# Seven block products for eight in the feed-forward gate and up products of a two-layer encoder trunk

### What is the reference?

```python
def rms_norm(x, g):
    xf = x.astype(jnp.float32)
    y = xf * lax.rsqrt(jnp.mean(xf * xf, axis=-1, keepdims=True) + NORM_EPS)
    return (y * g.astype(jnp.float32)).astype(x.dtype)

def swiglu_ffn(x, w_gate, w_up, w_down):
    return (jax.nn.silu(x @ w_gate) * (x @ w_up)) @ w_down

def block(x, s0, i):
    h = swiglu_ffn(rms_norm(x, norm_pre[i, 0]), ffn_w_gate[i, 0], ffn_w_up[i, 0], ffn_w_down[i, 0])
    x = x + 0.5 * rms_norm(h, norm_post[i, 0])
    ...                                    # the token mixer
    h = swiglu_ffn(rms_norm(x, norm_pre[i, 2]), ffn_w_gate[i, 1], ffn_w_up[i, 1], ffn_w_down[i, 1])
    x = x + 0.5 * rms_norm(h, norm_post[i, 2])
    return x, st
```

### Which lines change?

For every later column block the two halves of the input width (k 0 to 3, k 4 to 7) of token tiles 0 and 1, and the two halves of the gate and up weights, are treated as a 2 x 2 product and made with seven block products (each four k steps, 12 matmuls) where there were eight. Token tile 2 keeps its four. So a block has 11 block products, 132 matmuls of 128 x 512, where it had 144.

It needs four sums of weight chunks for each block. `S_COL` (up upper half + up lower half) and `S_ALL` (gate upper half + `S_COL`) are made by VectorE; `S_FOUR` and `S_ROW` by GpSimd, in place in the raw buffers, after `S_ALL` has been split. Each of the four is rounded and split like a loaded chunk, so that a block rounds and splits nine chunks (seven for gate and up, two for down) where it had six. Loaded bytes stay as they were. Five sums and differences of input halves ("forms") are made once in each feed-forward part by GpSimd; outside the first part TensorE transposes them (four 128 x 128 transposes each), ScalarE rounds and VectorE splits them. Partial products are copied out by ScalarE (`hold`) and combined by VectorE (`gate_sum`, `up_difference`). The raw buffers grow from 2 to 5, two of which lie over other tiles of the boundary between parts, and chunk slots are no longer taken in turn.

```diff
-NRAW = 2
+NRAW = 5
+FORMS = 5
...
-    CHUNKS_OF = {"ffn": 4 + 3 * (FB - 2) + 2, ...
+    CHUNKS_OF = {"ffn": 4 + 9 * (FC - 1) + 2, ...
...
+    B11, B21, S_ALL, S_COL, S_ROW, S_FOUR, B22, DOWN = range(8)
...
         def _(sp):
+                    load_block(1, B11, gate, 0)
+                    load_block(1, B21, gate, 4)
+                    if b > 0:
+                        sp.wait_ge(y_mm, 6 * b)
...
+                    load_block(1, S_COL, up, 0)
+                    load_block(1, B22, up, 4)
+                    if b > 0:
+                        sp.wait_ge(f_mm, FORMS * f)
                     move(0, 0, NT, moved_in)
...
         def _(act):
                     for c in range(1, FC):
-                        for t in range(NT):
-                            silu(c, t)
+                        round_chunk(at + S_COL)
+                        hold(c, 1, banks[6], P1, held_p1)
+                        silu_of_sum(c)
+                        hold(c, 2, banks[6], P6, held_u2)
+                        round_chunk(at + S_ROW)
                         if c == 1:
+                            act.wait_ge(f_lo, FORMS * (f + 1))
                             hi_h(0)
-                        round_chunk(at + 4)
-                        round_chunk(at + 5)
-                        round_chunk(at + 6)
+                        round_chunk(at + S_FOUR)
+                        silu(c, 2, X2, banks[7])
+                        round_chunk(at + B22)
+                        hold(c, 3, banks[6], P7, held_u3)
+                        round_chunk(at + DOWN)
+                        silu(c, 1, P4, banks[6])
+                        round_chunk(at + DOWN + 1)
+                        round_chunk(at + DOWN + 2)
...
         def _(dve):
+            def sum_blocks(b, c, chunk):
...
+                    dve.tensor_tensor(raw_col[:, :], raw_col[:, :], raw_22[:, :], ALU.add).then_inc(w_sum, 1)
...
+                    dve.tensor_tensor(raw_all[:, :], raw_all[:, :], raw_col[:, :], ALU.add).then_inc(w_sum, 1)
...
+                        split_chunk(at + S_COL)
+                        gate_sum(c)
+                        split_chunk(at + S_ROW)
+                        if c == 1:
+                            lo_h(0)
+                        split_chunk(at + S_FOUR)
+                        split_chunk(at + B22)
+                        up_difference(c, 1, P5, held_u3)
+                        split_chunk(at + DOWN)
+                        split_chunk(at + DOWN + 1)
+                        up_difference(c, 0, P3, held_u2)
+                        gated_rows(b, c, 0, held_u2, ...)
+                        gated_rows(b, c, 1, held_u3, ...)
+                        dve.wait_ge(step_mm, step_at(f, c, Y2))
+                        gated_rows(b, c, 2, banks[6][:, :], ...)
+                        split_chunk(at + DOWN + 2)
                         if c < FC - 1:
+                            split_chunk(at + DOWN + 3)
+                            sum_blocks(b, c + 1, S_COL)
+                            sum_blocks(b, c + 1, S_ALL)
+                            split_chunk(at + DOWN + 4)
                             lo_h(c)
...
         def _(pool):
+                if kind == "ffn":
+                    forms(b)
+                    for c in range(1, FC):
+                        at = chunk0[b] + block_chunk(c, B11)
+                        pool.wait_ge(*split_done(at + S_ALL))
+                        pool.wait_ge(w_sum, sum_at(ffn_no[b], c, S_ALL))
+                        pool.tensor_tensor(raw1[:, :], raw1[:, :], raw0[:, :], ALU.add).then_inc(late_sum, 1)
+                        pool.wait_ge(late_sum, late_at(ffn_no[b], c, S_FOUR))
+                        pool.tensor_tensor(raw0[:, :], raw0[:, :], raw3[:, :], ALU.subtract).then_inc(late_sum, 1)
...
         def _(pe):
+                        if b > 0 and plan[b][0] == "ffn" and (blk, t, k) == (1, 2, 3):
+                            turn_form(b, 4)
...
+                        if c == 1:
+                            pe.wait_ge(f_lo, FORMS * (f + 1))
+                        else:
+                            pe.wait_ge(rows_prod, prod_at(f, c - 1, 2))
+                        product(at + B11, x_part(0, 0), sums_bank, True).then_inc(step_mm, 1)
+                        if c > 1:
+                            pe.wait_ge(u_diff, diff_at(f, c - 1, 2))
+                        product(at + B21, x_part(0, 1), other_bank, True).then_inc(step_mm, 1)
+                        pe.wait_ge(held, held_at(f, c, 1))
+                        product(at + S_ALL, form(2), sums_bank, False).then_inc(step_mm, 1)
+                        pe.wait_ge(g_sum, (FC - 1) * f + c)
+                        product(at + B11, x_part(2, 0), other_bank, True)
+                        product(at + B21, x_part(2, 1), other_bank, False).then_inc(step_mm, 1)
+                        pe.wait_ge(held, held_at(f, c, 2))
+                        product(at + S_COL, form(1), sums_bank, False).then_inc(step_mm, 1)
+                        pe.wait_ge(rows_silu, ALL * f + NT * c + 2)
+                        product(at + S_ROW, form(0), other_bank, True).then_inc(step_mm, 1)
+                        pe.wait_ge(held, held_at(f, c, 3))
+                        product(at + S_FOUR, x_part(1, 1), sums_bank, False).then_inc(step_mm, 1)
+                        pe.wait_ge(u_diff, diff_at(f, c, 1))
+                        product(at + B22, form(3), other_bank, False).then_inc(step_mm, 1)
+                        pe.wait_ge(rows_silu, ALL * f + NT * c + 3)
+                        product(at + S_COL, x_part(2, 0), sums_bank, True)
+                        product(at + B22, form(4), sums_bank, False).then_inc(step_mm, 1)
```

More of the change, by code:

```diff
@@ L58, in build_trunk, with block_chunk, step_at, sum_at @@
     LAST = len(plan)
-    BLK = NT * (FC - 1)
     ALL = NT * FC
-    def gate_chunk(c):
-        return 4 + 6 * (c - 1)
+    B11, B21, S_ALL, S_COL, S_ROW, S_FOUR, B22, DOWN = range(8)
+    def block_chunk(c, which):
+        return 4 + 9 * (c - 1) + which
     def down_chunk(i):
-        return gate_chunk(i // 2 + 1) + 4 + i % 2 if i < FB - 2 else gate_chunk(FC) + i - (FB - 2)
+        return block_chunk(i // 2 + 1, DOWN + i % 2) if i < FB - 2 else block_chunk(FC, i - (FB - 2))
+    P1, P2, P6, X2, P7, P5, P4, P3, Y2 = range(1, STEPS + 1)
+    def step_at(f, c, step):
+        return STEPS * ((FC - 1) * f + c - 1) + step
+    def sum_at(f, c, which):
+        return 2 * ((FC - 1) * f + c - 1) + (S_COL, S_ALL).index(which) + 1
+    def late_at(f, c, which):
+        return 2 * ((FC - 1) * f + c - 1) + (S_FOUR, S_ROW).index(which) + 1
+    def held_at(f, c, which):
+        return 3 * ((FC - 1) * f + c - 1) + which
+    def diff_at(f, c, which):
+        return 2 * ((FC - 1) * f + c - 1) + which
+    def prod_at(f, c, t):
+        return ALL * f + NT * c + t + 1
     def u_chunk(i):
@@ L164, in build_trunk @@
         piece_in = [sem(f"piece_in{i}") for i in range(8)]
-        piece_hi = [sem(f"piece_hi{i}") for i in range(8)]
-        piece_lo = [sem(f"piece_lo{i}") for i in range(8)]
+        piece_hi = sem("piece_hi")
+        piece_lo = sem("piece_lo")
         z_first = sem("z_first")
@@ L196, in build_trunk @@
         head_mm = sem("head_mm")
-        g_mm = sem("g_mm")
-        u_mm = sem("u_mm")
+        step_mm = sem("step_mm")
+        w_sum = sem("w_sum")
+        late_sum = sem("late_sum")
+        held = sem("held")
+        g_sum = sem("g_sum")
+        u_diff = sem("u_diff")
+        f_rows = sem("f_rows")
+        f_mm = sem("f_mm")
+        f_hi = sem("f_hi")
+        f_lo = sem("f_lo")
         rows_silu = sem("rows_silu")
@@ L312, in build_trunk, with z_of, form_rows, form_parts @@
         first_of_gla = [chunk0[b] for b, (kind, _, _) in enumerate(plan) if kind == "gla"]
+        def z_of(b, t):
+            return z_third if b > 0 and t == 2 and b < LAST and plan[b][0] == "ffn" else z[:, t % 2, :]
+        def form_rows(b):
+            if b == 0:
+                return [x_cols[:, t, 4 * h:4 * h + 4, :] for t in range(NT) for h in range(2)]
+            return [z_of(b, t)[:, half(h)] for t in range(NT) for h in range(2)]
+        FORM_IN = 3, 2, 0, 1, 5
+        def form_parts(i):
+            if i == FORMS - 1:
+                return xhi[:, 0:4, tokens(1)], xlo[:, 0:4, tokens(1)]
+            return fhi[:, i], flo[:, i]
         def filled(n):
@@ L325, in build_trunk @@
                 for c in range(1, FC):
-                    for i in range(2):
-                        rel[gate_chunk(c) + i] = g_mm, BLK * f + NT * c
-                        rel[gate_chunk(c) + 2 + i] = u_mm, BLK * f + NT * c
+                    for chunk, step in ((B11, X2), (B21, X2), (S_ALL, P6), (S_COL, Y2), (S_ROW, P5), (S_FOUR, P4), (B22, Y2)):
+                        rel[block_chunk(c, chunk)] = step_mm, step_at(f, c, step)
                 for i in range(FB - 3):
@@ L347, in build_trunk @@
             freed += [rel[n] for n in range(size)]
```

(120 more changed lines are left out.)

228 lines of the change are left out of this document (134 added, 94 removed).

### What does the profiler show before the change?

The page is one execution under the profiler, slowest core; times in us unless marked ns, Lnnn a source line. Parts: engine busy times, 40 slices in busy tenths (PEclk is TensorE's granted clock), DMA queues, the critical chain, the costliest instruction groups (busy, mean ns, idle before and its releaser), DMA issues.

```text
span 2084.2 us, 23626 instructions
## 1 busy us (share of the span) xinstructions
PE 2074.9 (100%) x9688; PEld 1738.4 (83%) x9688; DVE 965.1 (46%) x984; ACT 711.9 (34%) x790; POOL 156.6 (8%) x159
## 2 busy tenths in 40 slices
PE   9999999999999999999999999999999999999998
PEld 7888888898788888888888888888999888888887
DVE  6433344636654444436443343465644464433334
ACT  5322322454333322224322233343333343322232
POOL 0000000002200000000000000010544400000000
PEclk9999999999999999999999999999999999999999
DMA  6554444464445444435444444444434335444442
GB/s 206 170 174 136 136 138 156 125 196 147 146 123 191 136 145 151 155 121 162 140 161 140 142 159 153 157 144 153 164 119 134 136 105 168 148 150 161 137 136 86
DMA packets 188608, 307.90 MB, mean 148 GB/s; under 512 B 16419, under 2 KB 88355, under 8 KB 188374
## 3 DMA queue, kind: packets, MB, share of 16 engines
q1 hardware_dynamic: 181926, 291.68, 42.6%
q0 software_dynamic: 4016, 13.67, 2.1%
q10 hardware_dynamic: 2560, 1.05, 0.2%
HBM read 273.31 MB, written 7.86 MB: 135 GB/s over the span
## 4 chain that ended last, share of the span: by engine, by line
PE 98%; DMA 1%; issue 1%; POOL 0%; DVE 0%; ACT 0%; DVEq 0%; POOLq 0%; ACTq 0%
PE bank L1407 19%; PE bank L1406 19%; PE bank L1405 19%; PE bank L1466 10%; PE bank L1467 10%; PE bank L1468 10%; PE bank L1456 2%; PE bank L1458 2%; PE bank L1457 2%; PE bank L1704 1%; PE bank L1390 1%; DMA gla_state_sample<-s_sb 1%; PE bank L1417 0%; PE bank L1555 0%; PE bank L1556 0%
## 5 line engine op out<-in xcount | busy, mean ns | idle before, releaser
L828 DVE TENSOR_TENSOR wlo_sb<-raw_sb,whi_sb 128x2048 fp32r<-128x2048 f32 x243 | 550.6, 2276 | 530.4 <-ACT whi_sb L505 530.3
L1405 PE MATMUL bank<-whi_sb,xhi_sb 128*128 128x512 f32 x1704 | 663.8, 390 | 0.0
L1407 PE MATMUL bank<-whi_sb,xlo_sb 128*128 128x512 f32 x1704 | 663.0, 389 | 0.0
L1406 PE MATMUL bank<-wlo_sb,xhi_sb 128*128 128x512 f32 x1704 | 662.9, 389 | 0.0
L505 ACT ACTIVATE whi_sb<-raw_sb 128x2048 fp32r<-128x2048 f32 x243 | 456.7, 1905 | 542.2 <-PE bank L1407 355.4
L1407 PEld LDWEIGHTS bank<-whi_sb,xlo_sb 128*128 128x128 f32 x1704 | 319.9, 188 | 66.3
L1406 PEld LDWEIGHTS bank<-wlo_sb,xhi_sb 128*128 128x128 f32 x1704 | 319.9, 188 | 66.0
L1405 PEld LDWEIGHTS bank<-whi_sb,xhi_sb 128*128 128x128 f32 x1704 | 319.9, 188 | 66.0
L1466 PE MATMUL bank<-whi_sb,hhi_sb 128*128 128x512 f32 x768 | 299.0, 389 | 0.0
L1468 PE MATMUL bank<-whi_sb,hlo_sb 128*128 128x512 f32 x768 | 298.8, 389 | 0.0
L1467 PE MATMUL bank<-wlo_sb,hhi_sb 128*128 128x512 f32 x768 | 298.8, 389 | 0.0
(11 more groups left out here) (167 smaller groups left out, 1423.6 us busy)
## 6 DMA issues: line engine op xcount, KB each, us to landing
raw_sb<-ffn_w_up SPq DMA_DIRECT2D x64, 1024.0 KB, 5.6
raw_sb<-ffn_w_down SPq DMA_DIRECT2D x64, 1024.0 KB, 4.9
raw_sb<-ffn_w_gate SPq DMA_DIRECT2D x62, 1024.0 KB, 5.3
raw_sb<-sgu_w_in SPq DMA_DIRECT2D x24, 1024.0 KB, 5.0
moved_sb<-turned_sb SPq DMA_DIRECT2D x448, 48.0 KB, 2.0
raw_sb<-sgu_w_out SPq DMA_DIRECT2D x12, 1024.0 KB, 4.9
raw_sb<-gla_w_in SPq DMA_DIRECT2D x11, 1024.0 KB, 5.2
raw_sb<-gla_w_out SPq DMA_DIRECT2D x4, 1024.0 KB, 5.6
```

What stands on the lines that cost most here:

```text
L828: dve.tensor_tensor(wlo[:, n % NSLOT, filled(n)], raw[:, n % NRAW, filled(n)], whi[:, n % NSLOT, filled(n)].bitcast(F32), ALU.subtract).th ...
L1405: pe.matmul(out, xhi[:, k, tokens(t)], w_hi_part, start=k == 0, stop=False)
L1406: pe.matmul(out, xhi[:, k, tokens(t)], w_lo_part, start=False, stop=False)
L1407: mm = pe.matmul(out, xlo[:, k, tokens(t)], w_hi_part, start=False, stop=k == DK - 1)
```

### What were the times without the change?

| what | before |
|---|---|
| time, median of 3 | 2086.13 us |
| time of the profiled execution | not listed apart; the 3 runs took 2085.6 to 2086.25 us |
| span of the profiled execution | 2084.2 us |
| PE busy | 2074.9 us (100%), 9688 matmuls |
| PE weight loads | 1738.4 us (83%) |
| VectorE busy | 965.1 us (46%) |
| ScalarE busy | 711.9 us (34%) |
| GpSimd busy | 156.6 us (8%) |
| chain that ended last | PE 98%, DMA 1%, issue 1% |
| longest wait of PE for another engine | 2.0 us, one for VectorE |
| granted clock in all 40 slices | 9 tenths or more |

### What was expected?

The prediction took TensorE to bound the kernel: 2086 - 76 (fewer matmuls) + 8 (transposes) + 24 (first blocks) = 2042 us, with 2018 to 2072 us to hold it 8 times in 10 and 0.88 for faster.

### Did it help?

New time over old: 1.0841, so slower.

The changed kernel takes 2261.6 us, the median of 4 runs (2258.39 to 2264.18), beside 2086.19 us before: a ratio of 1.0841 (95% interval 1.0827 to 1.0854). The forecast was 2042 us.

A forecast was written before the change was run, and what follows sets the result against it.

The forecast's parts named there:

- VectorE's splits keep their length beside a busy GpSimd (2287 against 2276 ns): In steady blocks, VectorE's weight-chunk splits were claimed not to lengthen while GpSimd works: 2287 against 2276 ns.
- little waiting: In steady blocks, TensorE was expected to wait little; the forecast sum holds no term for it.
- GpSimd's own price: GpSimd's sum of 2048 elements in each block: some 5 us, two 10 us, scaled from 1.97 us for 768.
- a GpSimd at twice the price: Sums of 10 us, chunks 7 us late in 28 blocks, 190 us, near 2200 us; unlikely, 0.09 for any slower result.
- the price of another format: GpSimd's 1.88 us for 384 elements was set aside because that row writes another format than the sums.
- The saving: On TensorE: 336 matmuls fewer at 0.225 us, 76 us less; 60 added transposes at 0.14 us, 8 us more.
- the first block: Each part's first block lacks a down product to hide its preparation: 6 us a part, 24 us in all.

### Why was the prediction wrong?

**The main cause.** The change has GpSimd add 2048-column weight chunks, and while such an addition runs, a VectorE instruction with both inputs in SBUF does not get on. VectorE subtracts three times in a block to make the low part of the hidden rows, 0.69 us each alone; two of the three came to stand behind a GpSimd sum of 4.6 us and took 5.07 to 5.12 us. Behind them VectorE came too late with the gate sum, the addition of two partial products that frees a PSUM bank. TensorE waited 4.4 us for it in each of 24 steady blocks (106.1 us), and after one of these waits (215.3 to 219.7 us of the trace) it ran at 1.2 GHz for some 3 us. With the two sums on VectorE, behind the gate sum, the kernel took 2079.9 us instead of 2261.6: the choice of the engine cost 182 us (in the spans 114.6 us of TensorE's idle time and 68.6 us of slower matmuls). With the sums on GpSimd but the three subtractions moved out of their way it took 2099.1 us.

**The step that failed** was "VectorE's splits keep their length beside a busy GpSimd (2287 against 2276 ns)", from which the prediction took "little waiting" in steady blocks. What the runs showed in its place is the hold of 5.07 us on a 0.69 us subtraction, and 4.4 us of waiting in each steady block. The number for the splits was right and did not show what it was taken for. It was a mean of 28 splits in 230 us. Only eight of them met a computation of GpSimd, and seven of these had started first: they kept their 2.28 us, and it was GpSimd that was held. The trace of before had the answer in the spread of two other operations (duration min/median/max in ns), one of VectorE and one of GpSimd:

```profile
L1235 DVE TENSOR_TENSOR mixed_sb<-mixed_sb,u_act_sb x24: 545/549/2066, 1484.6 to 1662.1; 128x384 f32<-128x384 f32 x24
L1361 POOL TENSOR_TENSOR ulo_sb<-mixed_sb,uhi_sb x23: 1000/1022/2899, 1487.6 to 1662.8; 128x384 fp32r<-128x384 f32 x23
```

One VectorE instruction of one shape takes 0.55 us or up to 2.07 us: the longest (1484.55 to 1486.62 us) stands behind a GpSimd addition that ends at 1486.20. And one GpSimd instruction of one shape takes 1.0 us or up to 2.90 us: a long one starts at 1513.86 us, while a split of VectorE runs (1513.61 to 1515.89), and ends at 1516.76. A sum of 5 us was about to stand in a stretch where VectorE is needed at once.

The Trainium skill says this outright ("SBUF — State Buffer", section "Who interferes with whom"): a VectorE instruction with two SBUF inputs contends with a GpSimd instruction that reads SBUF, and the second to issue is blocked for the whole instruction, while one SBUF input outside the 2-port modes does not contend. This case's traces agree: 5.07 us for a subtraction of 0.69, a sum of 6.56 for 4.61 behind a running split, and a gate sum with a PSUM input at its 0.68 us beside a running sum.

**GpSimd's own price was right.** The prediction put 5 us on a sum; in the steady blocks they took 5.0 and 4.9 us behind VectorE's subtractions, and a sum that started first took 4.6 us. The Trainium skill ("GPSIMD Engine Reference", section "Elementwise — side-by-side cycle accounting") gives 4497 ns for such an add of 2048 float32 columns, close to the 4.61 us here. The weight chunks made of GpSimd's sums were in time, too: TensorE waited for none of them. The prediction also named a danger, a GpSimd at twice the price, whose late chunks would bring the kernel to 2200 us. That was the right engine with the wrong mechanism: not GpSimd's latency, but what it does to VectorE. Its price of 1.88 us for 384 columns was itself a mean over instructions held by VectorE (5 of those 10 took 2.5 to 2.9 us) and not, as was said, the price of another format: the others took 1.0 us. Its sum was off as well: two sums of 10 us, 4.2 us of rounding and splitting, and a turn at 16 us make 8 us in each of 28 blocks, 224 us, and 2266 us with the rest of the forecast. That this is near the measured 2261.6 us is chance.

**The saving was right.** The change takes away 336 matmuls, at 0.227 us each 76.3 us, and adds 60 transposes, at 0.14 us each 8.4 us; the counts of the trace agree (9688 - 336 + 60 = 9412). Set against the span of before, 2084.2 - 76.3 + 8.4 = 2016.3 us is what would stand without any new wait. The span of the changed kernel is 2260.0: 243.7 us over it. TensorE's busy time was 2092.8 instead of 2074.9 - 76.3 + 8.4 = 2007.0 us, so slower matmuls are 86 us, and its idle time grew from 9.3 to 167.2 us, 158 us.

**The clock was left out.** Those 86 us come with the waits: the granted clock was 1.000 before, 0.957 after, and 0.992 with the sums on VectorE, where slow matmuls are 2024.2 - 2007.0 = 17 us. The prediction counted waits at their own length only; here each 1 us of added idle time went with 0.4 to 0.5 us of slow matmuls (86 for 158 us, and 17 for 43 us with the sums on VectorE).

**The tail was left out, the first block was about right.** Even with the sums on VectorE the kernel is only 0.3% faster than before, 38 us above the forecast: in its span 2076.8 - 2016.3 = 60.5 us of the saving are gone. Of these 43 us are idle time and 17 us slow matmuls. The waits divide into the first block of each part (12.3 + 2.2 us, for the forms' low parts and a silu) and its tail (22.6 + 4.0 us, for the last down chunk and the last hidden rows). For the first block the prediction had put 24 us, and in the changed kernel as predicted it cost 12.0 + 11.0 = 23.0 us of waits (8.8 us of which go away with the sums on VectorE); for the tail it had put nothing. In the tail of a changed kernel, TensorE waits 6.2 us for a chunk that ScalarE rounds only after issuing eight copies of the hidden rows (5.5 to 6.0 us), which follow sixteen more on the sync queue. In the trace of before these sixteen begin at 362.14 us in the first part, and with the three subtractions moved behind the split at 361.94 us, although TensorE had 84 matmuls less to do and reached the last down products at 363.1 instead of 371.4 us. So the chain of copies did not come earlier with TensorE, and its slack was used up. This is read from the traces; no run took that chain away.

### What carries over to other kernels?

Before an elementwise operation goes to GpSimd, list what VectorE does in the same microseconds: every VectorE instruction with two SBUF inputs may be held for the whole GpSimd instruction, however short it is itself (here 5.07 us for 0.69), and so may everything behind it in VectorE's order. If VectorE has room for the work, leave it there (here: 128 us more work, 182 us less time); if not, order the VectorE instructions so that those with a PSUM input or with slack fall beside it, or cut the GpSimd instruction into pieces. And look for such meetings in the spread of one shape (min, median, max), on both engines, since the one that started first keeps its length; a mean over a stretch in which they seldom meet hides them.

### What did the runs show that was not expected?

- At the end of an instruction the waiting engine went first: in the steady block from 204 us on, VectorE's second subtraction got on at the end of GpSimd's first sum although GpSimd had its second one ready, and the third subtraction then waited for that. So two sums back to back held up VectorE twice, 5.11 and 5.07 us.
- Cutting a sum of 4.61 us into four costs GpSimd itself little (four pieces in 5.04 us), but VectorE's instructions then slip in between them, and the sum that meets them ends after 8.4 us. The kernel took 2127.5 us so, instead of 2261.6.
- After a wait of 4.4 us TensorE's granted clock was at 1.2 GHz for some 3 us (219.75 to 222.9 us of the trace), and the mean over the changed kernel was 0.957; before the change, with no wait over 2.0 us, it was 1.000.
